# Gate buffer in halves of 64 tokens, 24 score tiles beside each top-k, a pruned second top-k level, and a value stage released by quarters

### What does this kernel compute?

```python
q = (xb @ wq).reshape(PEER_BLOCK, PEER_HEADS, 2, PEER_DK)
s = jnp.einsum("nhpk,pek->nhpe", q, subkeys)          # 8 heads, 2 sides, 128 keys
sv, si = lax.top_k(s, PEER_TOPK)                      # level 1: 16 of 128, 16 times
cand = (sv[:, :, 0, :, None] + sv[:, :, 1, None, :]).reshape(PEER_BLOCK, PEER_HEADS, PEER_TOPK * PEER_TOPK)
fv, fi = lax.top_k(cand, PEER_TOPK)                   # level 2: 16 of 256 sums, 8 times
i1 = jnp.take_along_axis(si[:, :, 0], fi // PEER_TOPK, axis=-1)
i2 = jnp.take_along_axis(si[:, :, 1], fi % PEER_TOPK, axis=-1)
idx = i1 * PEER_NKEYS + i2                            # one of 16384 experts
g = jax.nn.softmax(fv.astype(jnp.float32), axis=-1).astype(xb.dtype)
act = jax.nn.gelu(jnp.einsum("nhed,nd->nhe", U[idx], xb), approximate=False)
return jnp.einsum("nhe,nhed->nd", g * act, V[idx])
```

### What was edited?

- The gate buffer STAGE becomes two halves of 64 tokens. The 48 gate steps of a layer are six halves of 8 steps; gates of one half are written to DRAM in 4 pieces (of 32 rows i1 each, 1 MB as before) beside steps 3 to 6 of the next half. The 8 plain tiles per store are gone from between.
- S_LEVEL1 goes from 6 to 12: 24 score tiles beside each top-k. S_REST becomes 8.
- The second level looks at 64 of the 256 sums (rank a of one side with rank b of the other in four blocks, CAND; a sum outside them has at least 16 at or above it). Positions are turned into ranks by comparisons with the blocks' first positions, and the first side's key is a sum of differences (DK) over a one-hot staircase.
- The last half's stores have a semaphore per quarter (`s_glast`); the first gates and GELU values of the value stage are read as soon as the first quarter has landed, into a buffer of their own (SIN_), and weighed ahead of the last two GELUs.

```diff
+CAND = ((0, 1, 16, 0), (1, 3, 8, 16), (4, 4, 4, 40), (8, 8, 1, 56))
+NCAND = 64
-S_LEVEL1, S_LEVEL2 = 6, 12
+S_LEVEL1, S_LEVEL2 = 12, 12
-TURNS = P // (2 * BATCH)
-S_STORE = 8
-PIECES = 8
-S_REST = P - TT * (S_LEVEL1 + S_LEVEL2) - TT * 2 * TURNS - (TT - 1) * S_STORE
+HALF = 64
+HALVES = T // HALF
+TURNS = HALF // (2 * BATCH)
+PIECES = 4
+S_REST = P - TT * (S_LEVEL1 + S_LEVEL2) - HALVES * 2 * TURNS
+        SIN_ = sb("SIN_", [P, 2, T])
-        STAGE = ar(0, P, P)
+        STAGE = [ar(k * P * HALF, P, HALF) for k in range(2)]
...
+                def store_step(half, first_step):
+                    def step(i, k):
+                        n = P // PIECES
+                        piece = 2 * i + k - first_step
+                        ins = sp.dma_start(GD[l, bass.ds(piece * n, n), :, half * HALF:(half + 1) * HALF].rearrange("i p t -> p i t"),
+                                           STAGE[half % 2][:, bass.ds(piece * n, n), :])
+                        ins.then_inc(s_gst, 16)
+                        s_step(l)(i, k)
+                    return step
+
+                for half in range(HALVES):
+                    s_tiles(sp, at, 2, s_step(l))
+                    if half:
+                        sp.wait_ge(s_gev, 4 + 16 * (HALVES * l + half))
+                        s_tiles(sp, at + 2, PIECES, store_step(half - 1, at + 2))
+                    else:
+                        s_tiles(sp, at + 2, PIECES, s_step(l))
+                    s_tiles(sp, at + 6, 2, s_step(l))
                     at += 2 * TURNS
...
+                s_tiles(sp, at, 2, s_step(l))
+                sp.wait_ge(s_gev, 4 + 16 * HALVES * (l + 1))
+                for q in range(PIECES):
+                    n = P // PIECES
+                    sp.dma_start(GD[l, q * n:(q + 1) * n, :, T - HALF:T].rearrange("i p t -> p i t"),
+                                 STAGE[(HALVES - 1) % 2][:, q * n:(q + 1) * n, :]).then_inc(s_glast[q], 16)
+                    s_step(l)((at + 2 + q) // 2, q % 2)
+                at += 2 + PIECES
+                sp.wait_ge(s_gst, 16 * PIECES * (HALVES - 1) * (l + 1))
+                sp.wait_ge(s_glast[0], 16 * (l + 1))
+                for k in range(2):
+                    if l:
+                        sp.wait_ge(s_wlo, P * l)
+                    sp.wait_ge(s_sst[k], 16 * (P // 2 * l + 2))
+                    load_gs(l, k, k)
                 for i in (P // 2 - 1, P // 2):
                     for k in range(2):
                         s_step(l, load=False)(i, k)
...
+                v_loads(1, quarter)
+                for q in range(1, PIECES):
+                    sp.wait_ge(s_glast[q], 16 * (l + 1))
...
+                    v_loads(q * quarter, (q + 1) * quarter)
@@ ScalarE
-                for tile in range(TT):
-                    if tile:
-                        act.wait_ge(s_gst, 16 * PIECES * (TT * l + tile))
+                for half in range(HALVES):
+                    if half >= 2:
+                        act.wait_ge(s_gst, 16 * PIECES * ((HALVES - 1) * l + half - 1))
...
-                    if tile + 1 < TT:
-                        s_tiles(act, at, S_STORE, s_step)
-                        at += S_STORE
                 s_tiles(act, at, S_REST - 2, s_step)
-                gelu(P // 2 - 1, 0)
-                gelu(P // 2 - 1, 1)
...
                 w_hi(0, 0)
+                gelu(P // 2 - 1, 0)
+                gelu(P // 2 - 1, 1)
@@ TensorE
-                for tile in range(TT):
+                for half in range(HALVES):
                     with pe.Fori(0, TURNS) as i:
                         for k in range(2):
                             s_tile(at // 2 + i, k)
-                            gates(tile, i, k)
+                            gates(half, i, k)
                     at += 2 * TURNS
-                    if tile + 1 < TT:
-                        s_tiles(pe, at, S_STORE, s_tile)
-                        at += S_STORE
@@ VectorE
-                    for a in range(TOPK):
-                        if a == 8:
+                    for a, na, nb, at in CAND:
+                        if a == 4:
                             next_u()
-                        ins = V.tensor_tensor(CA[:, :, a * TOPK:(a + 1) * TOPK],
-                                              side[:, :, 1, :], side[:, :, 0, a:a + 1].to_broadcast([P, HEADS, TOPK]), ALU.add)
+                        ins = V.tensor_tensor(CA[:, :, at:at + na * nb].rearrange("p h (a b) -> p h a b", a=na),
+                                              side[:, :, 1, 0:nb].unsqueeze(2).to_broadcast([P, HEADS, na, nb]),
+                                              side[:, :, 0, a:a + na].unsqueeze(3).to_broadcast([P, HEADS, na, nb]), ALU.add)
-                    own.do(top16(V2, FIU, CA, CA2, HEADS, ((0, 0), (1, 0), (1, 3), (1, 6), (2, 2), (3, 2))))
+                    own.do(top16(V2, FIU, CA, CA2, HEADS, ((1, 0), (1, 4), (2, 0), (3, 0))))
...
-                    own.mark(V.tensor_scalar(FAU[:, :], fi, 4, None, ALU.logical_shift_right))
-                    own.mark(V.tensor_scalar(FBU[:, :], fi, TOPK - 1, None, ALU.bitwise_and))
+                    own.mark(V.tensor_copy(FP, fi))
+                    own.mark(V.tensor_copy(DK[:, :, 0:1], keys[:, :, 0, 0:1]))
+                    own.mark(V.tensor_tensor(DK[:, :, 1:TOPK], keys[:, :, 0, 1:TOPK], keys[:, :, 0, 0:TOPK - 1], ALU.subtract))
...
+                    own.mark(V.tensor_scalar(BM1, FP, 16.0, -8.0, ALU.is_ge, ALU.mult))
+                    own.mark(V.tensor_scalar(BM2, FP, 40.0, -4.0, ALU.is_ge, ALU.mult))
+                    own.mark(V.tensor_scalar(FB, FP, 56.0, -3.0, ALU.is_ge, ALU.mult))
+                    next_u()
+                    own.mark(V.tensor_tensor(EQ[:, :, :], FP.unsqueeze(2).to_broadcast([P, PICKS, TOPK]),
+                                             ROWAT[:, :].unsqueeze(1).to_broadcast([P, PICKS, TOPK]), ALU.is_ge))
+                    own.wait()
+                    own.do(V.tensor_tensor(BM1, BM1, BM2, ALU.add))
+                    own.do(V.scalar_tensor_tensor(out=BMASK[:, :], in0=BM1, scalar=15.0, in1=FB, op0=ALU.add, op1=ALU.add))
+                    own.do(V.tensor_tensor(FBU[:, :], fi, BMASK[:, :], ALU.bitwise_and))
...
-                        for h in range(HEADS):
-                            e = eq[:, h * TOPK:(h + 1) * TOPK, :]
-                            ins = V.tensor_tensor(e, e, keys[:, h, s:s + 1, :].to_broadcast([P, TOPK, TOPK]), ALU.mult)
+                        e = eq.rearrange("p (h j) k -> p h j k", h=HEADS)
+                        ins = V.tensor_tensor(e, e, row.unsqueeze(2).to_broadcast([P, HEADS, TOPK, TOPK]), ALU.mult)
```

More of the change, by code:

```diff
@@ L283, in build_step @@
         s_gst = sem("s_gst")
+        s_glast = [sem(f"s_glast{i}") for i in range(PIECES)]
         u_in = [sem(f"u_in{i}") for i in range(2)]
@@ L459, in load_gs @@
             def load_gs(l, t, k):
-                for dst, src in ((GIN, GD), (GEL, SD)):
+                for dst, src in ((GIN, GD), (SIN_, SD)):
                     sp.dma_start(dst[:, k, :], src[l, bass.ds(t, 1), :, :].rearrange("a p t -> p (a t)")).then_inc(g_in[k], 16)
@@ L787, in s_step, with gates @@
                     gelu(i, k)
-                def gates(tile, turn, group):
-                    act.wait_ge(s_gm, 4 + 32 * (TT * l + tile) + 4 * turn + group + 1)
-                    nc.scalar.activation(STAGE[:, :, bass.ds(16 * turn + 4 * group, 4)].rearrange("p i t -> p t i"),
+                def gates(half, turn, group):
+                    act.wait_ge(s_gm, 4 + 16 * (HALVES * l + half) + 4 * turn + group + 1)
+                    nc.scalar.activation(STAGE[half % 2][:, :, bass.ds(16 * turn + 4 * group, 4)].rearrange("p i t -> p t i"),
                                          PS[:, 3 + group, :].rearrange("p (t i) -> p t i", t=4), ACT.Copy).then_inc(s_gev, 1)
@@ L826, in _ @@
                             s_step(at // 2 + i, k)
-                            gates(tile, i, 2 * k)
-                            gates(tile, i, 2 * k + 1)
+                            gates(half, i, 2 * k)
+                            gates(half, i, 2 * k + 1)
                     at += 2 * TURNS
-                    if tile + 1 < TT:
-                        s_tiles(act, at, S_STORE, s_step)
-                        at += S_STORE
                 s_tiles(act, at, S_REST - 2, s_step)
-                gelu(P // 2 - 1, 0)
-                gelu(P // 2 - 1, 1)
                 def w_hi(i, k):
@@ L1098, in s_tile, with gates @@
                     ins.then_inc(s_S, 1)
-                def gates(tile, turn, k):
-                    b = 2 * TURNS * (TT * l + tile) + 2 * turn + k
+                def gates(half, turn, k):
+                    b = 2 * TURNS * (HALVES * l + half) + 2 * turn + k
                     pe.wait_ge(s_oh, b + 1)
@@ L1191, in _ @@
             dve.wait_ge(s_cst, 16 * 5)
+            for a, na, nb, at in CAND:
+                own.mark(V.tensor_copy(ROWAT[:, a:a + na], IOTA[:, at:at + na * nb:nb]))
```

(6 more changed lines are left out.)

82 lines of the change are left out of this document (34 added, 48 removed).

### What did one profiled run look like?

How to read it: one execution, slowest core, us unless ns; L and a number is a source line. 1 busy time by engine, 2 the same in 40 slices (tenths; PEclk the granted TensorE clock), 3 DMA queues, 4 the chain that set the end, 5 groups by cost and what they waited for, 6 DMA issues and landing times.

```text
span 3506.2 us, 54673 instructions
## 1 busy us (share of the span) xinstructions
PE 3121.3 (89%) x15772; PEld 2711.1 (77%) x15772; DVE 2117.2 (60%) x3748; ACT 1217.7 (35%) x1642; POOL 656.9 (19%) x292
## 2 busy tenths in 40 slices
PE   7878999888879798999998989888979798999997
PEld 3645886685769797888886979888879797888885
DVE  1323494684958573555556555999958573555554
ACT  1223332222425252333334243333425252333333
POOL 0200042331334331000000002444334331000000
PEclk8979999999999999999999999999999899999998
DMA  5422445454373747676774424444373747676763
GB/s 162 144 73 84 137 127 170 146 151 126 99 193 103 211 134 217 224 225 224 225 225 135 126 78 139 133 137 130 106 198 101 212 134 220 224 225 224 225 225 121
DMA packets 525254, 569.35 MB, mean 162 GB/s; under 512 B 46824, under 2 KB 489476, under 8 KB 525188
## 3 DMA queue, kind: packets, MB, share of 16 engines
q1 hardware_dynamic: 524900, 568.43, 53.0%
q10 hardware_dynamic: 288, 0.13, 0.0%
HBM read 466.05 MB, written 102.37 MB: 162 GB/s over the span
## 4 chain that ended last, share of the span: by engine, by line
issue 69%; PE 18%; POOL 10%; DMA 1%; SPq 1%; POOLq 0%; ACT 0%; DVE 0%; DVEq 0%; ACTq 0%
PE PS L1121 15%; POOL ULO L592 9%; PE PS L884 1%; DMA MODR<-in_mod_w_dram 1%; PE PS L921 0%; PE PS L900 0%; POOL AR L579 0%; POOLq L589 0%; SPq L402 0%; PE PS L890 0%; DMA RAW<-in_a_out_w_dram 0%; PE PS L946 0%; POOL AR L584 0%; PE PS L948 0%; PE PS L947 0%
## 5 line engine op out<-in xcount | busy, mean ns | idle before, releaser
L592 POOL TENSOR_TENSOR ULO<-UT,UHI 128x1024 fp32r<-128x1024 f32 x256 | 627.1, 2450 | 2123.6 <-ACT UHI L778 2123.6
L1095 PE MATMUL PS<-HH,UHI 128*128 128x384 f32 x2048 | 728.2, 356 | 161.2 <-POOL ULO L592 160.9
L1426 DVE STREAM_TRANSPOSE UT<-URAW 128x1024 f32<-128x1024 f32 x256 | 553.1, 2161 | 348.0 <-DMA URAW<-in_peer_u_dram 340.4
L1096 PE MATMUL PS<-HL,UHI 128*128 128x384 f32 x2048 | 707.6, 346 | 0.0
L1097 PE MATMUL PS<-HH,ULO 128*128 128x384 f32 x2048 | 706.8, 345 | 0.0
L778 ACT ACTIVATE UHI<-UT 128x1024 fp32r<-128x1024 f32 x256 | 271.3, 1061 | 919.9 <-DVE UT L1426 524.4
L1095 PEld LDWEIGHTS PS<-HH,UHI 128*128 128x128 f32 x2048 | 403.8, 197 | 186.9 <-issue 186.4
L1261 DVE TENSOR_TENSOR WLO<-RAW,WHI 128x1024 fp32r<-128x1024 f32 x322 | 394.5, 1226 | 240.5 <-ACT WHI L664 239.5
L1121 PE MATMUL PS<-WHI,EHI 128*128 128x512 f32 x1536 | 474.5, 390 | 14.6 <-issue 14.6
L1121 PE MATMUL PS<-WHI,ELO 128*128 128x512 f32 x1536 | 473.7, 390 | 0.0
L1121 PE MATMUL PS<-WLO,EHI 128*128 128x512 f32 x1536 | 473.7, 390 | 0.0
(11 more groups left out here) (173 smaller groups left out, 3100.8 us busy)
## 6 DMA issues: line engine op xcount, KB each, us to landing
URAW<-in_peer_u_dram SPq DMA_DIRECT2D x1024, 128.0 KB, 2.8
RAW<-in_peer_v_dram SPq DMA_DIRECT2D x256, 512.0 KB, 3.8
MODR<-in_mod_w_dram SPq DMA_DIRECT2D x48, 1024.0 KB, 5.4
gelu_dram<-GEL SPq DMA_DIRECT2D x256, 192.0 KB, 2.5
gates_dram<-AR SPq DMA_DIRECT2D x48, 1024.0 KB, 5.8
GIN<-gates_dram SPq DMA_DIRECT2D x256, 192.0 KB, 2.4
GEL<-gelu_dram SPq DMA_DIRECT2D x256, 192.0 KB, 2.6
RAW<-in_peer_wq_dram SPq DMA_DIRECT2D x32, 512.0 KB, 4.0
```

The costliest lines, as they stand in the source:

```text
L592: pool.tensor_tensor(ULO[k][:, :], UT[:, k, :], UHI[k][:, :].bitcast(F32), ALU.subtract).then_inc(s_ulo, 1)
L1095: nc.tensor.matmul(PS[:, k, 0:T], UHI[k][:, cols], HH[:, c_, :], start=c_ == 0, stop=False)
L1096: nc.tensor.matmul(PS[:, k, 0:T], UHI[k][:, cols], HL[:, c_, :], start=False, stop=False)
L1426: V.transpose(UT[:, k, :].rearrange("p (c b e) -> p c b e", c=KC, b=4), URAW[:, k, :, :].rearrange("p b (j c) -> p c b j", c=KC)).then_inc ...
```

### What were the times without the change?

| | |
|---|---|
| runs, median | 3478.49 us |
| the profiled execution | 3508.07 us |
| its span, first to last instruction | 3506.2 us |
| granted TensorE clock, mean | 0.949 of full speed |
| TensorE matmuls (PE) busy | 3121.3 us, 89% |
| VectorE (DVE) busy | 2117.2 us, 60% |
| ScalarE (ACT) busy | 1217.7 us, 35% |
| GpSimd (POOL) busy | 656.9 us, 19% |
| DMA | 569.35 MB, mean 162 GB/s |

### What was predicted before the run?

VectorE was taken to bound the top-k, TensorE later gate steps, DMA the store phase. Gates to value -151.2 and -138.1, top-ks +84: 3478.5 - 205.3 = 3273 us, range 3220 to 3400.

### What happened to the run time?

Run time went down by 4.0%.

The changed kernel takes **3377.26 us** (median; 3337.61 to 3412.12) against 3478.89 (3469.48 to 3487.19). The forecast was 3273 with a range of 3220 to 3400. The changed kernel's executions fall into two groups, 3338 to 3345 and 3410 to 3412 us, at one mean granted TensorE clock (0.963 to 0.965). The median lies between the groups, where no execution does: 3377.26 is 0.971 of the time before, and the ratio 0.9604 (95% interval 0.9571 to 0.9637) is that of the faster group alone. Experiment 1 shows what parts the groups, so a profile is compared here with the group that it belongs to. The profiled execution took 3412.12 us (span 3410.3), 95.95 less than the profiled one before.

A forecast was written before the change was run, and what follows sets the result against it.

The forecast's parts named there:

- Gate steps: 48 per layer: 8 at 7.56 us, then 39 spacings at 5.97, together 293.3 us per layer.
- slow phase: Gate steps at 7.56 us instead of 5.97, where GpSimd's subtraction stretches VectorE's one-hot comparison; taken for each layer's first half.
- Rival 1: All 48 gate steps stay slow: +45.5 us per layer, 3319 with one layer, 3364 with both; chance 0.17.
- p: DMA queue time of one 1 MB gate-store piece: taken as 5.35 us, bounds 4.45 (bytes alone) and 8.9 (packets alone).
- 4p - 18.1: Gate-step stall per half from four store pieces delaying loads of U, after slack: 3.3 us, 16.5 over five halves.
- Rival 3: Gate stores of 256 B packets are dear, each moved twice: 10.7 us a piece, +257 us, 3530 us; chance 0.08.
- Rival 2: Gate stores wholly hidden beside the gate steps, 4.5 us a piece, no stall: 3221 us; chance 0.14.
- End of the stage: Last gate step to first value matmul: 72.8 us falls to 43.3 with fewer store steps and no idle 7.3.
- Top-k: Six more score tiles beside each top-k, bound moving from VectorE to TensorE: +84 us over six, paid in advance.
- allowance of 2 us: Per top-k, for GpSimd slowing VectorE's two-input operations in their new forms; bounds 0 and 6.
- rival 4: Top-k stays bound by VectorE, new forms costing as the old or slowed by GpSimd: +48 us, 3321; chance 0.08.
- pruning is cover: In the top-k, pruning makes room for six tiles; without it VectorE needs 107 us, 3 to 4 above TensorE.

The follow-up runs named there:

- Experiment 1: The changed kernel run again with nothing edited: 3341.18 us, ratio 0.9553 to the kernel before.
- 8: Changed kernel with the value stage waiting for all gate stores, its first high part behind the last GELUs: 3355.53 us, ratio 0.9637 without the execution at 3431.
- (4): Changed kernel with GpSimd subtracting only 128 of 1024 columns, the rest of U's low part left out: 3224.79 us, ratio 0.9232.
- (5): Changed kernel with GpSimd's subtraction issued as two halves of 512 columns, nothing left out: 3277.52 us, ratio 0.9422.
- experiment 6: Changed kernel with the full second level of 256 sums put back, 24 tiles still beside each top-k: 3330.26 us, in two groups, no ratio given.

### Why was the prediction right, and where not?

**Direction and mechanism of the saving: right.** The store phases are gone, their tiles went beside the top-k and the gate steps, and the end of the stage is shorter. The time lies 104 us above the forecast, in the range, and about half of the 205 us that were forecast came out (101.6). One of the prediction's own signs says that it is wrong: the top-k periods of layer 1 are 116.0 us, where it gave 105 to 115. The other, 335 to 400 us from gates to value, holds by 2 us only (397.7). The sum's terms show why.

**Gate steps: the term that failed.** The forecast took the slow phase for the first half only (293.3 us of steps). In the profiles of this gate stage with the whole subtraction and the order unchanged it holds for all 48 or for none. Rival 1 named this outcome and its price: 398.6 us a layer, measured 397.6 and 397.7; 3319 with one layer, 3364 with both, where 3341 and 3411 came, since the top-ks cost more too. What it lacked is the cause, and so the chance of 0.17: each layer's phase is drawn where its gate stage starts, by which of GpSimd and VectorE is first by a tenth of a microsecond (experiment 1). By their times, at least one layer was slow in each of the changed kernel's executions. I had the evidence in the earlier trace rows and read it as a stretch that would pass, without asking what ended it. In layer 0 of the kernel before, the slow steps end at the store phase, which the change removed; that it is what ended them is read from this one stage and not tested. In layer 1 they end sooner, after four, in a single step of 11.72 us with no gate store beside it:

```profile
2482.04 4.28 DVE L1518 TENSOR_SCALAR MODR<-IOTA,PICK 128x128 f32<-128x128 f32 x8
...
2486.47 3.63 PE L1108 MATMUL PS<-MODR 128*128 128x128 f32 x16 [3.80 <-DVE MODR L1518]
```

GpSimd's operation had come to lie beside the eight small one-hots, TensorE stood 3.80 us, and its granted clock was 0.58 behind that (2486 to 2490). The steps after it are fast. So a slow stretch can also end by itself, and why it did here, and in none of the five slow stages in the new layout that were profiled (after, 1 and 8), is open.

**Stores beside gate steps: p too high, the sum form right.** I took p = 5.35 us and 3.3 us of stall per half. At the end of the stage the plain tiles with a store are 6.2 to 6.6 us apart, which less the 2.0 us of a tile's own loads is p = 4.4, the lower bound. The DMA queue is full there (share 1.04 from 1279 to 1298.2 us) and moves 265 GB/s with 8532 of its 10943 packets (reads and stores together) under 512 B, near the 273 of the earlier trace rows. ScalarE's GELU copies there:

```profile
1278.98 0.47 ACT L819 ACTIVATE GEL<-PS 128x384 f32<-128x384 f32 x1
1285.21 0.47 ACT L819 ACTIVATE GEL<-PS 128x384 f32<-128x384 f32 x1
1291.63 0.47 ACT L819 ACTIVATE GEL<-PS 128x384 f32<-128x384 f32 x1
1298.19 0.47 ACT L819 ACTIVATE GEL<-PS 128x384 f32<-128x384 f32 x1
```
With it 4p - 18.1 is below zero, and the fast layer of experiment 1 lost 5 us over five halves. Doubled stores check the form: 8 x 4.4 - 18.1 = 17.1 us per half, measured 14.6 on top of about 1, part of it through the lower clock. Free of the clock is SP's pace there: it issues the doubled stores at 2508.77, 2518.21, 2528.97 and 2538.91, (2538.91 - 2508.77)/3 = 10.05 us apart with the queue full, which less 2.0 leaves 8.05 for two pieces: p = 4.0, an estimate. **Rival 3** (small writes dear) falls with it: p = 10.7 would have made store steps of 12.7 us. The Trainium skill (DMA: Bandwidth & Descriptors, Specifications) says that the DMA does a read-modify-write below 512 B; no cost of that kind is seen here at 256 B, and the measurement decides. **Rival 2** was right on the stores, but not on the time, for the phase.

**End of the stage:** 43.3 forecast, 41.8 measured; experiment 8 shows that the quarters and the early load are worth 15 us, the removed idle time and a little more.

**Top-k: +84 forecast, +103.8 measured.** Tiles alone are 4.16 us apart as forecast, and TensorE is the bound between the gaps. But two spacings of 7.07 and 6.37 us stand where VectorE waits for GpSimd; they vanish with the short subtraction (4) and stay with the split one (5), so the length of one wait is not all of it. And the tail is 11.6 instead of 10.3. The period of layer 1 is 116.0 us, where the terms give 99.3 + 2 + 10.3 = 111.6; over the six top-ks it is 3.3 us each beyond the forecast. The allowance of 2 us (bounds 0 and 6) was for this and too small: the two spacings are 5.1 us over a tile's 4.16; rival 4 is half right. That pruning is cover rather than gain was right: 24 us (experiment 6).

**Sum:** 2 x 44.6 for the gates and 19.8 for the top-ks are 109; the profiled execution lies 3412.1 - 3302.8 = 109.3 above the forecast. The errors partly hide each other: in each layer the slow steps cost 62.5 us more than forecast (355.8 against 293.3), and the stores' 16.5 did not show beside them. Had both layers been fast, the estimate of 3273 in experiment 6 would have met the forecast to the microsecond, and that would have been luck: the gates then come 24 us a layer below their term (329.6 against 353.1), the top-ks 20 above theirs, and the 29.6 us taken off for the profiled execution before had no counterpart in the changed kernel, whose profiled 3412.12 lies beside an unprofiled 3409.96.

### What carries over to other kernels?

Where a GpSimd operation recurs once a step beside VectorE operations with two inputs, look at which of them stands in each step, and whether the order feeds itself: here a tenth of a microsecond at the start is worth 70 us at the end. A disturbance that looks like loss (the store phase) may be what resets such a rhythm, so ask of each thing removed what it ended, and read a stretch from the same start to the same end in both kernels: a last top-k that ended sooner here only handed its time to a long first gate step. Short GpSimd operations, issued in pieces, let VectorE in between: that one edit was worth 64 to 134 us.
